# Weight-half sums of the folded SwiGLU feed-forward, issued from GpSimd instead of VectorE

### What does this kernel compute?

```python
def swiglu(h, w13, w2):
    a, b = jnp.split(h @ w13, 2, axis=-1)
    return (jax.nn.silu(a) * b) @ w2

    h = rmsnorm(x, norm_w[2]) * (1.0 + m[:, :, 7]) + m[:, :, 6]
    x = x + 0.5 * m[:, :, 8] * swiglu(h, ffn2_w13, ffn2_w2)
```

### What does the change do?

The four sums of every folded tile leave VectorE's program and are put into GpSimd's, all four together per tile, with the same operands, the same semaphores and the same shapes. GpSimd's squares for the tiles of the second pass stand between them.

```diff
-        def sums(u):                    # VectorE: dve.wait_ge, nc.vector.tensor_tensor
...
-        def last_sum(u):
...
         def even(t, u, before):
...
             low(dve, A11, u)
-            sums(u)
             second_sum(t)
...
             low(dve, A12, u)
-            last_sum(u)
             c12(t)
...
         def odd(t, u, before, down=True, made=None):
...
                 low(dve, A11, u)
-                if not u.plain:
-                    sums(u)
             second_sum(t)
...
                 low(dve, A12, u)
-                if not u.plain:
-                    last_sum(u)
...
         t_sums(dve, 0)
-        sums(t1)
         low(dve, S2, t1)
...
         low(dve, A12, t1)
-        last_sum(t1)
...
     def gpsimd(pool):
+        def sums(u):
+            a, b1, b2 = raw_lower[:], raw_b[:, 0:D // 2], raw_b[:, D // 2:D]
+            pool.wait_ge(s["b_loaded"], u.n(16, 16, 16))
+            need(pool, left_ready[S1], u.n(1, 1))
+            nc.gpsimd.tensor_tensor(tmp[S1][:], b1, b2, ALU.add).then_inc(sum_ready[S1], 1)
+            pool.wait_ge(s["lower_loaded"], u.n(16, 16, 16))
+            pool.wait_ge(sum_ready[S1], u.n(1, 0, 1))
+            nc.gpsimd.tensor_tensor(b1, a, b1, ALU.subtract).then_inc(sum_ready[S3], 1)
+            need(pool, left_ready[S2], u.n(1, 0))
+            nc.gpsimd.tensor_tensor(tmp[S2][:], tmp[S1][:], a, ALU.subtract).then_inc(sum_ready[S2], 1)
+            pool.wait_ge(s["upper_loaded"], u.n(16, 16, 16))
+            need(pool, left_ready[S4], u.n(1, 0))
+            pool.wait_ge(sum_ready[S2], u.n(1, 0, 1))
+            nc.gpsimd.tensor_tensor(tmp[S4][:], raw_upper[:], tmp[S2][:], ALU.subtract).then_inc(sum_ready[S4], 1)
...
         t3_sum(pool, 0)
+        sums(Tile(0, 1, 0))
+        sums(Tile(1, 0, 0))
         made(2, square)
+        sums(Tile(1, 1, 0))
+        with pool.Fori(2, pairs - 1) as i:
+            sums(Tile(i, 0, 0))
+            sums(Tile(i, 1, 0))
+        sums(Tile(pairs - 1, 0, 0))
         made(3, square)
+        sums(Tile(pairs - 1, 1, 0))
         t3_sum(pool, 1)
+        sums(Tile(pairs, 1, 1))
+        with pool.Fori(pairs + 1, 2 * pairs) as i:
+            sums(Tile(i, 0, 1))
+            sums(Tile(i, 1, 1))
```

More of the change, by code:

```diff
@@ L1594, in c12 @@
             nc.vector.tensor_tensor(u2[:, t.par], bank[2], u2[:, t.par], ALU.add).then_inc(s["c12_ready"], 1)
-        def sums(u):
[L1597 to L1606, removed]
-        def last_sum(u):
[L1609 to L1612, removed]
         def even(t, u, before):
```

### What does the profiler show before the change?

The page is one execution under the profiler, slowest core; times in us unless marked ns, Lnnn a source line. Parts: engine busy times, 40 slices in busy tenths (PEclk is TensorE's granted clock), DMA queues, the critical chain, the costliest instruction groups (busy, mean ns, idle before and its releaser), DMA issues. The chain is left out here.

```text
span 2950.1 us, 59015 instructions
## 1 busy us (share of the span) xinstructions
PE 2778.9 (94%) x23048; PEld 2646.0 (90%) x23048; DVE 1898.4 (64%) x3623; ACT 988.9 (34%) x1830; POOL 456.8 (15%) x547
## 2 busy tenths in 40 slices
PE   7999999999999999999798978999799999899997
PEld 4999999999998989999687856899799999899997
DVE  4456656655637346543477757455888888788886
ACT  4211111111115233444265544222443334334432
POOL 4100111011004001222333323222200000100000
PEclk8999999999999999999799999999899999999999
DMA  6122222222202434435644341322122222122221
GB/s 272 58 72 72 85 85 79 78 78 85 71 15 95 132 116 174 146 130 179 173 108 113 82 150 68 122 91 70 54 78 86 92 85 76 61 92 88 89 97 65
DMA packets 204490, 292.41 MB, mean 99 GB/s; under 512 B 100993, under 2 KB 140289, under 8 KB 202657
## 3 DMA queue, kind: packets, MB, share of 16 engines
q1 hardware_dynamic: 189472, 262.40, 27.2%
q0 software_dynamic: 12608, 27.48, 2.9%
q10 hardware_dynamic: 2240, 0.13, 0.1%
HBM read 234.83 MB, written 55.12 MB: 98 GB/s over the span
## 5 line engine op out<-in xcount | busy, mean ns | idle before, releaser
L1810 PE MATMUL bank<-right_hi_ffn,left_lo_ffn 128*128 128x288 f32 x1240 | 372.6, 300 | 32.0 <-DVE u_ffn L1575 17.9
L1810 PE MATMUL bank<-right_lo_ffn,left_hi_ffn 128*128 128x288 f32 x1240 | 368.9, 298 | 0.0
L1810 PE MATMUL bank<-right_hi_ffn,left_hi_ffn 128*128 128x288 f32 x1240 | 367.9, 297 | 0.0
L873 DVE SCALAR_TENSOR_TENSOR x<-bank,gate,x 128x128 f32<-128x128 f32 (+1 forms) x480 | 235.9, 515 | 109.7 <-PE bank L1003 109.2
L2472 PE MATMUL bank<-h_hi_mix,wlo_in 128*128 128x384 f32 x840 | 289.9, 345 | 1.5 <-DVE h_lo_mix L241 1.5
L2472 PE MATMUL bank<-h_lo_mix,whi_in 128*128 128x384 f32 x840 | 283.4, 337 | 0.0
L2472 PE MATMUL bank<-h_hi_mix,whi_in 128*128 128x384 f32 x840 | 283.1, 337 | 0.0
L1810 PEld LDWEIGHTS bank<-right_hi_ffn,left_lo_ffn 128*128 128x128 f32 x1240 | 236.3, 191 | 37.6 <-issue 26.5
L1058 ACT ACTIVATE act_out_ffn<-bank 128x384 f32<-128x384 f32 x66 | 32.4, 491 | 648.2 <-PE bank L974 648.2
L1810 PEld LDWEIGHTS bank<-right_lo_ffn,left_hi_ffn 128*128 128x128 f32 x1240 | 236.8, 191 | 0.1
L1810 PEld LDWEIGHTS bank<-right_hi_ffn,left_hi_ffn 128*128 128x128 f32 x1240 | 236.5, 191 | 0.0
(11 more groups left out here) (364 smaller groups left out, 7034.5 us busy)
## 6 DMA issues: line engine op xcount, KB each, us to landing
raw_b_ffn<-in_ffn_w SPq DMA_DIRECT2D x66, 512.0 KB, 3.5
raw_d_ffn<-in_ffn_w SPq DMA_DIRECT2D x66, 512.0 KB, 3.7
ada_beside_ffn<-in_ada_w POOLq DMA_DIRECT2D x96, 256.0 KB, 3.5
raw_in<-in_w_in SPq DMA_DIRECT2D x35, 512.0 KB, 5.2
mix<-row_out SPq DMA_DIRECT2D x23, 576.0 KB, 3.2
raw_a_ffn<-in_ffn_w SPq DMA_DIRECT2D x22, 512.0 KB, 4.8
raw_lower_ffn<-in_ffn_w SPq DMA_DIRECT2D x44, 256.0 KB, 2.6
raw_upper_ffn<-in_ffn_w SPq DMA_DIRECT2D x44, 256.0 KB, 2.6
```

The costliest lines, as they stand in the source:

```text
L873: ins = nc.vector.scalar_tensor_tensor(xs, kit.banks[4 + d % 4][:, a:b], kit.gate[:, gate, d, cond:cond + 1], xs, ALU.mult, ALU.add)
L1810: mm = nc.tensor.matmul(out, w[:, j, cols], v[:, r, k], start=(opens and a == 0 and k == 0 and m == 0), stop=(a == len(terms) - 1 and k == ...
```

### How fast was the old version?

| What | Value |
|---|---|
| time, median of three | 2949.46 us |
| time of the profiled execution | 2952.15 us |
| its span in the trace | 2950.1 us |
| TensorE matmul busy | 2778.9 us (94%) |
| VectorE busy | 1898.4 us (64%) |
| ScalarE busy | 988.9 us (34%) |
| GpSimd busy | 456.8 us (15%) |
| mean granted TensorE clock | 0.976 |

### What was expected?

TensorE was taken to bound the stage, waiting only at the heads of the two passes. A relief of 11 us minus 2.5 us given back left 8.5 us gained: 2941 us, range 2934 to 2952.

### What happened to the run time?

The kernel now needs 0.83% more time.

| | before | after |
|---|---|---|
| time, median of four | 2949.42 us | 2972.88 us |
| ratio (95% interval) | | 1.0083 (1.0065 to 1.0100) |
| span of the profiled execution | 2950.1 us | 2972.2 us |
| TensorE matmul busy | 2778.9 us | 2780.9 us |
| VectorE busy | 1898.4 us | 1925.0 us |

The kernel became slower by 0.83%. VectorE gave up 168 operations and is busier than before. The part ahead of the folded feed-forward varies by up to 8 us between profiled executions, although nothing in it was changed, so stretches are compared from marks inside the stage. From VectorE's first reciprocal of the stage to the end of the span the kernel before takes 890.0 us (2060.14 to 2950.1) and the changed one 915.1 us (2057.13 to 2972.2), 25.1 us more, which matches the medians.

The account below looks back on a forecast made before the run.

Parts of the forecast that it names:

- The price of the stretching: On VectorE beside GpSimd work, two-SBUF-input operations stretch from 0.68 to 1.15 us, giving back about 2 us per tile.
- the forecast's 2.7: On VectorE, the change takes away four sums of 0.68 us each, about 2.7 us per tile.
- All but hidden in the steady part: In the steady part, the giveback of about 2 us per tile from stretched VectorE operations hardly shows.
- Shorter VectorE work brings nothing in the steady part: Steady part of the second pass: TensorE is busy 100.00 of 100 us, so shorter VectorE work gains nothing.
- The relief of 11 us: About 3.5 us at each pass head, 2.1 us of a 5.9 us wait, some 2 us of small ones.
- The giveback there: At the heads, stretching costs 2 to 3 us as new sums meet low parts and activation sums; 2.5 us subtracted.
- The rival: All eleven or so two-input VectorE operations per tile stretch, 5.2 us against 2.7 saved: 2962 us; slower overall 0.08.
- The sums' own length on GpSimd: On GpSimd, each moved sum takes an estimated 1.3 to 1.6 us, 5 to 6.5 us per tile.
- that they fit into GpSimd's time: On GpSimd, 5 to 6.5 us of sums fit a 17.5 us tile, as weights arrive most of a tile ahead.

### Why was the prediction wrong?

**The outcome and its cause.** A small gain was forecast, 2941 us; the kernel took 2972.88 us against 2949.42 us, 0.83% slower. The main cause is that a VectorE operation with two SBUF inputs stands still while a GpSimd operation that started before it reads SBUF: beside the moved sums such operations of VectorE took 125 us longer in all, and TensorE waited for them. With the GpSimd sums cut to 32 columns, and every wait and hand-over kept, the kernel took 2923.4 us. So the change is made of a relief of about 24.5 us and a loss of about 48 us that came with the long sums (24.5 plus the 23.5 us by which the change is slower). With all sums left on VectorE and four reading GpSimd operations per tile put beside them, for which nothing waited, it took 3063.3 us instead of 2947.8; with fills in their place, which write only, 2944.9 us. The Trainium skill says the same in "SBUF — State Buffer", section "Who interferes with whom": a VectorE instruction with two SBUF inputs contends with a GpSimd instruction that reads SBUF, not with one that only writes it. The runs agree, with 3063.3 against 2944.9 us. A VectorE sum with one PSUM input kept its 0.45 us beside GpSimd's sums (19 cases).

**The price of the stretching was the step that failed most.** The prediction saw the mechanism in the trace, a sum on VectorE taking 1.15 us instead of 0.68 beside GpSimd's squares, and took 2 us per tile for it, all but hidden. Those neighbours were 128x288 squares of about 1 us. The moved sums are 128x512 and take 1.3 to 1.6 us, and a VectorE operation that starts beside one waits for nearly all of it: 128x288 operations went from 0.45 us to 0.86 to 1.0 us in the mean, and to 1.54 us in single cases, the low part of A12 from 695 to 1589 ns in the mean of 44. Over 15 tiles VectorE was busy for 248.5 us with the long sums and 202.0 us with the short ones, 3.1 us per tile against the forecast's 2; the sums' absence had saved it only 2.1 us per tile (233.4 to 202.0), against the forecast's 2.7, which counted each sum at its full 0.68 us.

**"All but hidden in the steady part" failed as well.** A mean load of 86% left room on paper, but the stretching isn't spread over the tile. The weights land at a fixed point of it, so in the steady odd tiles the three sums meet the same three operations, the silu product, the low part of A12 and the low part of g. These are followed on VectorE's in-order queue by what TensorE's next down-projection and its next u need. From the x addition ahead of them to the end of second_sum VectorE took 11.5 us (2309.79 to 2321.33) instead of 10.3 us (2306.80 to 2317.10), 1.2 us more, and the pair of tiles grew by 1.2 us as well (9.3 us over 7.5 pairs).

**"Shorter VectorE work brings nothing in the steady part" was wrong too.** TensorE's busy share of 100.00 of 100 us between 2740 and 2840 us was taken for a full engine. With VectorE relieved (the trace of the kernel with sums of 32 columns; us, then busy time and instructions of TensorE, its weight loads, VectorE, ScalarE and GpSimd) the same share held 758 matmuls instead of 754:

```profile
2740.00:2840.00 100.00, 100.00 (x758) 100.00 (x758) 73.26 (x148) 39.84 (x78) 8.93 (x23) 1.00 0.27 89
```

Matmuls overlap (they start 0.13 us apart and each lasts 0.29 us in the trace), so short holds vanish in the busy time, and a pair of tiles took 35.1 to 35.5 us before where 35.0 us are enough. The weight loads' busy share gave a hint, 99.64 us before against 100.00. TensorE had hardly any slack against VectorE's chain, so what that chain gained in length, 1.2 us per pair, is also what the pair gained.

**The heads.** The relief of 11 us was too small: with short sums the head of the first pass took 8.0 us less, the stretch around the head of the second 7.7 us (109.7 against 117.3 us), and the steady tiles 5.5 us. The granted clock took part: its mean over the first head, where it is partly at 1.2 and partly at 2.4 GHz, was 0.93 instead of 0.90, with TensorE busy for 84% instead of 81% of that stretch; how many of the 8.0 us that is was not separated. The giveback there, taken as 2.5 us, was 12 us at the first head (128.92 against 116.99 us). The stretching of the activation sums, from 1.36 to 2.33 and 2.27 us, isn't part of these 12 us but comes on top: the first folded tile's sums were kept at full width in the run with short sums, which shows the same 2.33 and 2.26 us. TensorE's long wait there was 9.3 us in both, against 8.1 us in the kernel before. A part of the 12 us was a hand-over after all: three sums in a chain take GpSimd 4.0 us after the weights land (2105.26 to 2109.25), ScalarE stood 5.2 us for the last of them, VectorE 4.3 us for ScalarE, and TensorE 5.4 us for VectorE's sum of products at L1589, against 1.4 us with short sums.

**The rival.** The forecast's way to the other side (all eleven or so two-input operations of a tile stretched by 0.47 us, 5.2 us in all, VectorE full, TensorE held by 0.3 us in each tile, 2962 us) came nearest: the stretching did outweigh the relief, and VectorE did hold TensorE. It was not right in its parts. Only the operations that a sum meets grew, by 3.0 us per tile (125 us over 42 tiles), while the low parts of the weight sums stayed at 692 to 703 ns; VectorE stood at 90%, not at 100%; and the steady tiles lost 0.6 to 0.7 us each, not 0.3. Every slower outcome together got a chance of 0.08.

**What stood.** The sums' own length on GpSimd (1.29 to 1.62 us in the mean of each, against an estimate of 1.3 to 1.6), that they fit into GpSimd's time, and that in the steady part nobody waits for their results. That last point made the move look free: the cost of the steady part isn't in any wait row that names GpSimd, it is in the durations of VectorE's own operations.

**What stays open.** Whether the same four sums, placed beside operations with a PSUM input, would keep the relief of 24.5 us was not tried: raw weights have one buffer, so the sums can't begin earlier, and VectorE needs their results soon after.

### What carries over to other kernels?

Before elementwise work moves from VectorE to GpSimd, look which VectorE operations will run beside it: those with two SBUF inputs stand for what is left of the reading GpSimd operation that they meet (up to 1.1 us beside a sum of 1.3 us here), those with a PSUM input lost nothing. Here 2.1 us of relief per tile were paid with 3.1 us, and moving only the fourth sum, which starts at another point of the tile than the other three, gained 0.2% (2940.9 against 2947.8 us). Read the margin of TensorE from matmuls per microsecond against a relieved run, not from its busy share, and the margin of an in-order engine from the one stretch that the bottleneck waits for, not from its mean load.

### What did the runs show of the hardware?

- The blocking goes both ways: a GpSimd sum that started inside a blocked VectorE operation took 1.74 us instead of 1.29, and 2.22 and 2.37 us beside VectorE's 128x1152 sums. A 128x1152 low part that VectorE began while GpSimd's eight affine steps ran kept its 1.36 us, and the eight steps took 5.88 us; where it met only their last 0.47 us, they took 4.65 us and the low part 1.68 us.
- A fill of 128x864 on GpSimd (0.82 us) and VectorE's two-input 128x512 operation (0.68 us) ran at the same time with neither stretched.
- A 128x32 sum on GpSimd took 0.25 us at the least, where a 128x512 sum takes 1.27 to 1.29 us when nothing stretches it, so a sixteenth of the columns left a fifth of the time. The means by sum, 275 to 561 ns, hold waits for VectorE: beside the low part of A12 the same sum took 0.70 us.
